# In two of four feed-forward up stages, the gate's bias goes to ScalarE and the gated product to GpSimd

## What was changed

In the two up stages that have a convolution, the gate's bias is no longer added in VectorE's product. ScalarE adds it in place to `tg` (Identity with bias), after it has split the pair's second unit; GpSimd then waits for the biased gate and for the SiLU and makes the product `av`. VectorE leaves these stages' pairs after `tg`; it waits instead for the product two pairs back before it writes `tg` again. The other two up stages are as they were.

```diff
 # ScalarE, pair(u, s, j)
                     if not last:
                         act.wait_ge(S("unit_done"), u + 2)
                         ahead(u + 1, s + 1)
+                    if conv is not None:
+                        act.wait_ge(S("ffn_tg"), jb + 1)
+                        A(tg[:, par, 2:N], tg[:, par, 2:N], ACT.Identity, bias=tg[:, par, N:N + 1]).then_inc(S("ffn_gate"), 1)
 ...
 # VectorE
                 def second_half(gate, u, s, j):
+                    if conv is not None and s >= u0 + 4:
+                        dve.wait_ge(S("ffn_product"), j + (base - 1))
                     times_rstd(gate, u + 1, s + 1, N).then_inc(S("ffn_tg"), 1)
                     dve.wait_ge(S("ffn_tg"), j + (base + 1))
                     dve.sem_inc(S("acc_used"), 1)
 ...
                         second_half(gate, u, s, j)
+                    if conv is not None:
+                        return
                     dve.wait_ge(S("ffn_silu"), j + (base + 1))
                     dve.wait_ge(S("a_ready"), j + (base + 1))
                     V.scalar_tensor_tensor(out=av[:, par, 0:M], in0=gate[:, N - M:N], scalar=gate[:, N:N + 1], in1=sl[:, par, 0:M], op0=ALU.add, op1=ALU.mult).then_inc(S("ffn_product"), 1)
 ...
 # GpSimd, low_parts(i, n, N, M)
+                    if i < 2:
+                        pool.wait_ge(S("ffn_gate"), j + (i * FT + 1))
+                        pool.wait_ge(S("ffn_silu"), j + (i * FT + 1))
+                        pool.wait_ge(S("a_ready"), j + (i * FT + 1))
+                        G.tensor_tensor(av[:, j % 2, 0:M], tg[:, j % 2, 2:M + 2], sl[:, j % 2, 0:M], ALU.mult).then_inc(S("ffn_product"), 1)
                     pool.wait_ge(S("a_hi"), j + (i * FT + 1))
                     G.tensor_tensor(a_lo[:, j, 0:M], av[:, j % 2, 0:M], a_hi[:, j, 0:M].bitcast(F32), ALU.subtract).then_inc(S("a_ready"), 1)
```

## The computation

```python
def conv_ffn(h, w_up, conv_w, w_down):
    u, gate = jnp.split(h @ w_up, 2, axis=-1)
    u = causal_dwconv(u, conv_w)
    return (jax.nn.silu(u) * gate) @ w_down

def first_block(...):                        # DEPTH = 2
    for i in range(DEPTH):
        ...                                  # a mixer, added to h
        h = layer_norm(ALPHA * h + mix, ln_mix_g[i], ln_mix_b[i])
        h = layer_norm(ALPHA * h + conv_ffn(h, ffn_w_up[i], ffn_conv[i], ffn_w_down[i]),
                       ln_ffn_g[i], ln_ffn_b[i])
```

## Where the time went without the edit

| what | value |
|---|---|
| time, median of 3 runs (lowest to highest) | 1436.71 us (1435.71 to 1438.62) |
| profiled execution: its time / span of its trace | 1433.68 us / 1431.9 us |
| busy share PE / DVE / ACT / POOL | 98% / 73% / 65% / 26% |
| granted TensorE clock, mean of the span | 1.00 of full speed |
| share of the chain that ended last: PE / DVE / ACT | 69% / 18% / 6% |
| ACT rounding of a unit (`w_hi`, L1112), mean | 1052 ns |
| DVE low part of a unit (`w_lo`, L1734), mean | 1339 ns |

### Its profile

How to read it: one execution, slowest core, us unless ns; L and a number is a source line. 1 busy time by engine, 2 the same in 40 slices (tenths; PEclk the granted TensorE clock), 3 DMA queues, 4 the chain that set the end, 5 groups by cost and what they waited for, 6 DMA issues and landing times.

```text
span 1431.9 us, 30911 instructions
## 1 busy us (share of the span) xinstructions
PE 1400.7 (98%) x11120; PEld 1348.1 (94%) x11120; DVE 1039.0 (73%) x1654; ACT 929.2 (65%) x1554; POOL 378.6 (26%) x376
## 2 busy tenths in 40 slices
PE   8999999999999999999999999999999999999998
PEld 7899889999999999999998789999999979999998
DVE  7867766888748978887489758665488665866557
ACT  5633437555876476557877767557787786655866
POOL 4243002423205214323055115221033201612002
PEclk9999999999999999999999999999999999999999
DMA  6533215555665555555655236555656614655562
GB/s 215 173 106 95 69 38 160 162 178 177 188 192 149 177 175 162 175 177 181 204 158 177 60 103 187 181 182 179 199 161 176 192 44 132 192 179 189 187 191 91
DMA packets 62728, 226.04 MB, mean 158 GB/s; under 512 B 6960, under 2 KB 8240, under 8 KB 62640
## 3 DMA queue, kind: packets, MB, share of 16 engines
q1 hardware_dynamic: 61776, 221.87, 50.0%
q10 hardware_dynamic: 864, 3.01, 0.6%
HBM read 223.80 MB, written 1.05 MB: 157 GB/s over the span
## 4 chain that ended last, share of the span: by engine, by line
PE 69%; DVE 18%; issue 6%; ACT 6%; DMA 1%; DVEq 1%; POOL 0%; SPq 0%; ACTq 0%
PE bank L409 18%; PE bank L410 17%; PE bank L411 17%; DVE w_lo L1734 7%; DVE cv L2132 2%; ACT w_hi L1112 2%; PE bank L454 1%; DVE x_lo L1765 1%; PE bank L443 1%; DVE tu L1788 1%; DMA raw<-w 1%; DVE tg L1788 1%; PE bank L447 1%; PE bank L864 1%; PE bank L865 1%
## 5 line engine op out<-in xcount | busy, mean ns | idle before, releaser
L409 PE MATMUL bank<-x_hi,w_hi 128*128 128x258 f32 (+5 forms) x2096 | 600.9, 287 | 8.8 <-DVE w_lo L1734 5.7
L411 PE MATMUL bank<-x_hi,w_lo 128*128 128x258 f32 (+5 forms) x2096 | 594.0, 283 | 0.0
L410 PE MATMUL bank<-x_lo,w_hi 128*128 128x258 f32 (+5 forms) x2096 | 593.6, 283 | 0.0
L1734 DVE TENSOR_TENSOR w_lo<-raw,w_hi 128x1024 fp32r<-128x1024 f32 x295 | 390.5, 1339 | 47.2 <-ACT w_hi L1112 31.6
L409 PEld LDWEIGHTS bank<-x_hi,w_hi 128*128 128x128 f32 x2096 | 395.6, 189 | 16.2 <-issue 13.0
L410 PEld LDWEIGHTS bank<-x_lo,w_hi 128*128 128x128 f32 x2096 | 396.1, 189 | 0.4
L411 PEld LDWEIGHTS bank<-x_hi,w_lo 128*128 128x128 f32 x2096 | 395.8, 189 | 0.0
L1112 ACT ACTIVATE w_hi<-raw 128x1024 fp32r<-128x1024 f32 x299 | 313.0, 1052 | 117.8 <-PE bank L411 94.3
L1732 DVE SCALAR_TENSOR_TENSOR w_lo<-raw,negmean,w_hi 128x1024 fp32r<-128x1024 f32 x120 | 155.5, 1300 | 144.5 <-ACT w_hi L1110 143.3
L409 PE MATMUL bank<-a_hi,w_hi 128*128 (+2 forms) x704 | 198.3, 282 | 2.5 <-DVE w_lo L1732 2.5
L411 PE MATMUL bank<-a_hi,w_lo 128*128 (+2 forms) x704 | 198.0, 281 | 0.0
(11 more groups left out here) (443 smaller groups left out, 2212.0 us busy)
## 6 DMA issues: line engine op xcount, KB each, us to landing
raw<-w SPq DMA_DIRECT2D x419, 512.0 KB, 3.7
h<-h SPq DMA_DIRECT2D x2, 544.0 KB, 5.8
out<-h SPq DMA_DIRECT2D x8, 128.0 KB, 1.9
T<-cs ACTq DMA_DIRECT2D x1, 960.0 KB, 6.6
con_b<-cb ACTq DMA_DIRECT2D x1, 712.0 KB, 4.4
smx<-pin ACTq DMA_DIRECT2D x1, 512.0 KB, 5.3
con_g<-ca ACTq DMA_DIRECT2D x1, 421.5 KB, 6.3
prm<-par ACTq DMA_DIRECT2D x1, 202.0 KB, 4.6
```

The costliest lines, as they stand in the source:

```text
L409: pe.matmul(o, wh, xh, start=first, stop=False)
L410: pe.matmul(o, wh, xl, start=False, stop=False)
L411: return pe.matmul(o, wl, xh, start=False, stop=last)
L1734: V.tensor_tensor(w_lo[:, slot, :], raw[:, slot, :], w_hi[:, slot, :].bitcast(F32), ALU.subtract).then_inc(S("lo_ready"), 1)
```

## Measured

Slower: a run takes 0.82% more time than it did.

The changed kernel took 1446.89 us (median of 4 runs, 1446.7 to 1447.52) against 1436.21 us before (median of 4): ratio 1.0082, 95% interval 1.0066 to 1.0097, slower by 11 us. The interval lies wholly above 1, so the loss is clear of the noise, but it is under 2%. The profiled execution took 1446.9 us, its span 1445.1 us, at a granted TensorE clock of 0.999.

The account below looks back on a forecast made before the run. TensorE and VectorE were taken as near their limit before, a cycle through ScalarE's order as the bound after: pairs at about 6.4 us add some 20 us, less 2 at stage ends, giving 1454 us, range 1437 to 1474.

Parts of the forecast that it names:

- the chance of 0.78 for slower: Direction of the whole kernel's time: chances of 0.11 faster, 0.11 same, 0.78 slower.
- The product leaves VectorE, which gives a few us back: Both stages: 0.49 us per pair leaves VectorE; TensorE regains at most about 3 us in the first, 1.4 in the second.
- The cycle takes 6.4 us by medians, 6.05 by the shortest durations: ScalarE's program order, per pair: median durations sum to 5.94 us, 6.4 with nine hand-overs; shortest durations give about 6.05.
- Pairs took 6.11 and 5.76 us before: Pair times from VectorE's eight instructions per pair: 81 us by 106/8 pairs, first stage; 85 us by 118/8, second.
- Two us less for the pairs at the stages' ends: Pairs at a stage's ends: 2 us to be taken off the some 20 us of added time.
- GpSimd and VectorE slow each other, which could make it 35 us: GpSimd's subtraction (maximum 1.82 us) and VectorE's tap (0.97) show mutual slowing; the added product could raise the loss to 35 us.
- On the other side the cycle closes in 5.7 us: 1432 us: Strongest opposite case: ScalarE and GpSimd run ahead, TensorE gets its idle time back; 1432 us, chance of faster 0.11.
- The steady pairs were to add 20 us: Pairs of both stages rise to about 6.4 us: 0.3 times 22 plus 0.6 times 22, some 20 us.

## Review

### Why the prediction was right, and which terms were off

The main cause: the change put ScalarE's bias (0.51 us) and GpSimd's product (0.74 us) between two instructions of ScalarE's own order. ScalarE rounds a pair's product before it splits the next pair's first unit, so that unit, the first tap and VectorE's taps behind it all wait for GpSimd. These steps close a cycle: bias, product, rounding, next first unit, taps, SiLU, second unit, next bias. In one pair it took 6.03 us, without TensorE. The kernel got slower by 11 us (1446.89 for 1436.21). With the same instructions on the same engines, and only the rounding put after the next pair's first tap, it took 1429.63 us, against 1435.05 for the kernel before on that chip. The prediction had this cycle and the direction; the chance of 0.78 for slower fits in so far as the loss is clear of the noise, though both the loss forecast (1.2%) and the loss measured (0.8%) are under 2%.

- *The product leaves VectorE, which gives a few us back.* Right, and hidden. VectorE's busy time in 81 us of the first stage fell from 72.3 to 57.2 us, but it then stood 12.1 us waiting for ScalarE's tap. With the rounding moved a gain shows: 5.4 us (0.26% to 0.51%, so 3.7 to 7.3 us), where the prediction gave 4.4 us at the most from TensorE's idle shares in two windows. Over the whole stages (242 to 376 and 539 to 672 us) TensorE showed 3.1 us idle in each, 6.2 in all. Whether the rounding's new place alone brings a part of the gain isn't shown.
- *The cycle takes 6.4 us by medians, 6.05 by the shortest durations.* Right in kind, a little long by the medians. Pairs took 6.24 and 6.16 us in the two stages without their last three, and 6.14 and 6.06 in the five middle pairs, where the cost shows best. The sum took VectorE's first tap at the 0.67 us of before, a median that holds many taps of 0.95 us and more beside GpSimd's layer norm instructions; after, it took 0.50. It also counted ScalarE's instructions in full, though the next one can start about 0.1 us before the record of the last one ends: a rounding of 0.42 us was followed by the next unit 0.33 us after its start.
- *Pairs took 6.11 and 5.76 us before.* This is the step that mis-sized the second stage: counting VectorE's instructions in a window and dividing by eight is off by the instructions cut at the edges. The starts of the rounding give 6.06 and 5.99 us. The growth was 0.18 and 0.17 us per pair in the mean, not 0.3 and 0.6. It came mostly from five pairs in the middle of each stage (5.68 to 6.14 us in the first, 5.64 to 6.06 in the second). In the others the kernel before already took 6.0 to 6.3 us, so that the cycle had little to add.
- *Two us less for the pairs at the stages' ends.* Wrong in sign. In the last three steps of each stage ScalarE also averages units for the next stage, 1.04 us each, and one of these lies in the cycle ahead of the bias: 7.1 us per pair against 6.05 before, 6.5 us in both stages together, half of all that was lost. ScalarE was nearly full there before the change, with 0.41 us idle in one such pair. An added instruction of the bias's size that nobody waits for cost about 0.3 us per step there, 2 us in all; the rest came with the wait for GpSimd, about 1.1 us per pair.
- *GpSimd and VectorE slow each other, which could make it 35 us.* Not the cause here. A spare product on GpSimd and a spare instruction on ScalarE, added to the kernel before and read by nobody, cost 3 us (1438.01 for 1435.05). With one more instruction in the cycle, though (0.51 us on ScalarE ahead of the bias), the time rose to 1482.67 us, about 36 us over the changed kernel where 0.51 us in each of 44 pairs makes 22. In every second pair GpSimd's product then started just behind VectorE's `w_lo` (the low part of a unit) and took 1.70 us in place of 0.76.
- *On the other side the cycle closes in 5.7 us: 1432 us.* With the bias instruction left out (and so the gate's bias missing from the result) the kernel took 1431.03 us. Half a microsecond in the cycle decides between slower than before and faster.

The two errors of size partly cancelled, and that the total came near is in part luck. The steady pairs were to add 20 us and added 6.5; the ends were to save 2 us and added 6.5. In all, 18 us were forecast and 11 measured (13 between the two traces).

The Trainium skill, page "Perfetto Trace Analysis", section "Optimizing Scalar/DVE Operations", warns that moving work between VectorE and GpSimd might not help because they share a port. The measured outcome agrees that it did not help, but for another reason: the runs put 3 us on the load and the rest on the order of ScalarE's instructions.

### What to carry to other kernels

When work moves to another engine, follow its result to the next instruction that waits for it, and ask what stands behind that wait in the same engine's order: here a rounding that nobody needed soon held up a unit that everybody needed. Sum such a cycle per step and compare it with the step time read from the starts of one instruction, the odd steps at a stage's ends included. An instruction that waits for a slow helper belongs after the urgent work of the next step; double buffers, which were there already, make room for it.

### What the runs showed of the hardware

GpSimd's product of 256 or 260 columns took 0.64 to 0.76 us when it started first, and VectorE's one-column product, when it started 0.1 to 0.4 us behind it, then took 0.38 to 0.60 us in place of 0.16. In the kernel with one more ScalarE instruction both orders occur. When a `w_lo` of VectorE (1.23 us) had started 0.04 us earlier, it ran at its usual length and the product took 1.70 us; when the product was 0.11 us ahead of a `w_lo`, the product took 0.75 us and the `w_lo` 1.72. The Trainium skill, page "SBUF — State Buffer", section "Who interferes with whom", says that a VectorE instruction with two SBUF inputs contends with a GpSimd instruction that reads SBUF, and that issue order decides who blocks; the traces here agree. What was not expected is the leverage of it: a delay of about 0.4 us moved the product from one side of that start to the other and cost about 1 us more in every second pair.
